# A hybrid attention and state-space layer on eight cores: projections and gate matmuls handed out by generators inside the attention and SSD loops

## The chip, the cores and the metric

The kernel runs on the 8 cores of one Trainium2 chip. Every core runs the same program on its own data. The time is device microseconds of the slowest core, from its first to its last instruction, for one execution of the whole layer.

## The reference, cut to what matters

One decoder layer for 8 prompts of 2048 tokens (one per core) and 128 single new tokens (16 per core). The model width is 1024, attention has 16 query heads and 4 key/value heads of 64 with a window of 128, the state-space branch has 32 heads of 64 with a state of 128 in 4 groups.

```python
h = rms_norm(x, norm_mix)
q, k, v, z, xbc, dt_raw, gates = jnp.split(h @ w_in, IN_SPLITS, axis=-1)
q = rope(rms_norm(q.reshape(b, t, N_HEADS, HEAD_DIM), q_norm), pos)
k = rope(rms_norm(k.reshape(b, t, KV_HEADS, HEAD_DIM), k_norm), pos)
o_attn = window_attention_prompt(q, k, v, attn_sinks)      # softmax with a sink
xc, conv_state = causal_conv(xbc, conv_prev, conv_w, conv_b)   # 4 taps, then silu
xs, Bm, Cm = jnp.split(xc, [D_INNER, D_INNER + SSM_GROUPS * D_STATE], axis=-1)
dt = jax.nn.softplus(dt_raw + dt_bias)
y, h_fin = ssd_scan(xs, dt, A, Bm, Cm, ssm_h0)             # chunks of 128
o_ssm = rms_norm((y + d_skip * xs) * silu(z), ssm_norm)
g_attn, g_ssm = jnp.split(jax.nn.sigmoid(gates), 2, axis=-1)
mixed = g_attn * (o_attn @ w_attn_o) + g_ssm * (o_ssm @ w_ssm_o)
x = x + mixed @ w_out
x = x + jnp.square(jax.nn.relu(rms_norm(x, norm_mlp) @ w_up)) @ w_down
```

## The kernel before

The prompt of a core is walked in 8 tiles of 256 tokens (`do_tile`, two blocks `s` of 128 tokens each), and then one pass with `is_sample` set handles the 16 single tokens. Tiles are numbered 0 to 7 here. Everything of one tile is written out in this order, which I name by letters:

- A: load `xt`, normalize, transpose into `hT` (`norm_to_hT`).
- B: attention, block by block. For each block: 24 matmuls of 512 columns for q, k and v; Square, mean, Sqrt, norm gains and rotary (about a dozen VectorE instructions); transposes into `kT` and `qT`; then four groups `g` of four heads. A group is: 4 score matmuls (`ps<-kT,arena`), the mask added on VectorE (`ps,masks`), Exp on ScalarE, 8 transposes on TensorE, a copy of them on ScalarE, 8 matmuls with the values (`ps<-vaug,arena`), and the division by the sum on VectorE.
- D: for 8 column blocks, `oT` times `w_attn_o` and `hT` times the attention gate weights (8 matmuls of 256 columns each), Sigmoid on ScalarE, and their product into `mixT` on VectorE.
- E1: the projections of the state-space branch: z (4 weight tiles by 2 blocks, 8 matmuls of 512 columns and a Silu each), dt (two small ones with Abs, Exp, Ln), and 24 channel blocks of x, B and C. Such a conv unit is 8 matmuls of 256 columns, Copy and Identity on ScalarE, three taps (`SCALAR_TENSOR_TENSOR`) and two small copies of `hal` on VectorE, and Silu on ScalarE. After the 8th and the 16th of them `xc8` is transposed.
- E2: the SSD scan, two blocks of four groups. A group is: `Rg` on VectorE, two float32 matmuls with `stri_r` on TensorE, Exp on ScalarE, three VectorE products, 8 small matmuls and two of 512 columns, then eight more VectorE instructions that end in `hst`. The last one of a group comes ahead of `Rg` of the next.
- F: for 8 column blocks, `onT` times `w_ssm_o` (16 matmuls), `hT` times the second gate (8 matmuls), Sigmoid, product, sum into `mixT`.
- G: `w_out`, residual and second norm. H and I: the MLP, up and down.

The order of the work is the order of the code. `Sched.add` appends each operation to the list of its engine, and `emit_queue` puts a semaphore wait and then the instruction out in that order, so each engine works strictly through its list. What the code writes first, the engine does first, even where a later instruction could already run. PSUM banks go round by `alloc_ps`. Weights go through a ring of 4 slots (`NSLOT`), in the order of `tile_seq`; `w_done` gives slots back and issues the next loads on the GpSimd queue. In tile 0 weights come as float32 from the inputs, and in later ones as bfloat16 from the scratch tensor `wscr`.

All instructions go through helpers, so the profile gives the helpers' lines: L546 `mm`, L549 `tr`, L552 `tt`, L561 `stt`, L572 `act`, L576 a copy on ScalarE, L578 a copy on VectorE.

Of the kernel before, what the change touches and what calls it, by code (L numbers as in the profile page):

```python
# [63 lines left out]
class Sched:  # L64
# [241 lines left out]
def build_program(do_sample=True, ntile=NTILE, debug=False, stop_after=None, max_ops=None):  # L306
# [7 lines left out]
    with contextlib.ExitStack() as st:  # L314
# [305 lines left out]
        def do_tile(t, is_sample):  # L620
            R = NSMP if is_sample else 128
            nsb = 1 if is_sample else NS
            NTOK = R * nsb
# [32 lines left out]
            for s in range(nsb):
                blk = 16 if is_sample else t * NS + s
# [43 lines left out]

                if not is_sample and t == 0:
                    dbg("q%d" % s, q_r)
                    dbg("k%d" % s, kf)
                    dbg("v%d" % s, vf)
                if not is_sample:
# [22 lines left out]
                    for g in range(4):  # L729
                        smg, ppg, pTg = sm[g % 2], pp[g % 2], pT[g % 2]  # L730
                        bs = alloc_ps(2)
                        for hh in range(4):
# [47 lines left out]
            w_done(3)  # L780
            sg = [carve([128, TT], F32) for _ in range(2)]
            for ct in range(2):
                wao = w_next()
                wga = w_next()
                for j in range(4):
                    cb = ct * 4 + j
                    boa = alloc_ps(1)
                    bga = alloc_ps(1)
                    proj_a(boa, oT, oT.tok(), NTOK, wao, j)
                    proj_a(bga, hT, hT.tok(), NTOK, wga, j)  # L790
                    sgb = sg[cb % 2]
                    act(sgb.ap[:, :NTOK], ps[:, bga, 0:NTOK], AF.Sigmoid, [pstok(bga)], [sgb.tok()])
                    tt("dve", mixT.ap[:, cb, :NTOK], ps[:, boa, 0:NTOK], sgb.ap[:, :NTOK], ALU.mult,
                       [pstok(boa), sgb.tok()], [mixT.tok(cb, cb + 1, 8)])
                w_done(2)

            if stop_after == "D":
                raise StopBuild()
# [497 lines left out]
```

How the kernel before makes its waits and increments, by code:

```python
    def emit_queue(self, q, e, sems_c, sems_d, final_wait=False):  # L196
        for op in self.queues[q]:
            waits_c, waits_d = self.plan[id(op)]
            for (pe_, i) in waits_c:
                e.wait_ge(sems_c[pe_], self.sigcount[pe_][i])
            for d in waits_d:
                e.wait_ge(sems_d[d.dsem], d.dval)
            ins = op.fn(e)
            if op.dma:
                ins.then_inc(sems_d[op.dsem], 16)
            elif op.signal:
                ins.then_inc(sems_c[q], 1)
        if final_wait:
            for key, d in self.dma_last.items():
                e.wait_ge(sems_d[key], d.dval)
```

## Time and profile before

| What | us |
|---|---|
| median of 2 runs | 4636.28 |
| the two runs | 4587.3 and 4685.25 |
| the profiled execution | 4602.99 |
| span of its slowest core (core 6) | 4601.4 |
| spans of all cores | 4570.1 to 4601.4 |
| mean granted TensorE clock | 0.66 of 2.4 GHz |
| starts of the loads of `xt`, tiles 0 to 7 | 35, 660, 1130, 1601, 2075, 2565, 3035, 3502 |
| start of the pass for the single tokens | 3976 |

The profile is read from the slowest core, and times are counted from its first instruction. A steady tile takes 470 to 474 us (tile 4, with the clock at 0.81 in dense stretches, 490), tile 0 takes 625 us, and the pass for the single tokens the last 625 us. The stretches of tile 3 are used below: B 1618.3 to 1724.8, D to 1741.0, z to 1755.8, the rest of E1 to 1842.5, E2 to 1957.3, F to 1990.0.

### The profile page before, as it was taken

What the parts mean: (1) busy time and instruction counts of PE and PEld (TensorE: products, weight loads), DVE (VectorE), ACT (ScalarE), POOL (GpSimd) and SP (SyncE); (2) the same over time, 40 slices, a digit from 0 to 9 for tenths busy, and PEclk for the clock granted to TensorE, in tenths of its full rate; (3) what the DMA queues carried; (4) which work ended last, traced back from release to release, by engine and by line L of the source; (5) the groups of instructions that cost most, each with busy time, mean ns of one, the idle gap of its engine ahead of it and who ended that gap; (6) DMA issues with size and microseconds to landing.
All of it is one profiled execution on the core that took longest, in us unless ns stands there. A gap on an engine that the chain in (4) does not pass through costs nothing.

```text
span 4601.4 us, 40554 instructions; the slowest of 8 cores (4570.1 to 4601.4 us)
## 1 busy us (share of the span) xinstructions
PE 2061.2 (45%) x12764; PEld 1276.6 (28%) x12843; DVE 1796.8 (39%) x3137; ACT 1085.6 (24%) x1993; POOL 217.8 (5%) x382
## 2 busy tenths in 40 slices
PE   2432554337442734283526552554245524654223
PEld 1221323224231423151415231333133313311102
DVE  2154112452345233523363235423543254234783
ACT  1232103321232123212322133223312332101001
POOL 0000000000000100010000000000000000000000
PEclk8765776658575857585656665776567656766556
DMA  4781981206030603051303330243124311704456
GB/s 100 145 167 27 193 201 59 98 26 213 28 128 0 236 29 129 0 192 74 111 18 138 119 111 27 98 141 120 37 78 160 122 37 72 233 24 154 123 146 211
DMA packets 154362, 497.57 MB, mean 108 GB/s; under 512 B 11336, under 2 KB 93224, under 8 KB 106824
## 3 DMA queue, kind: packets, MB, share of 16 engines
q0 software_dynamic: 91168, 387.54, 28.4%
q1 hardware_dynamic: 62984, 107.43, 7.2%
q8 instruction: 107, 1.75, 0.2%
q14 instruction: 103, 0.84, 0.1%
HBM read 468.13 MB, written 74.42 MB: 118 GB/s over the span
## 4 chain that ended last, share of the span: by engine, by line
PE 32%; DVE 29%; ACT 13%; DMA 12%; issue 9%; SPq 4%; DVEq 1%; ACTq 0%; another core or an unknown queue 0%; POOL 0%; POOLq 0%
PE ps L546 28%; DVE arena L552 15%; ACT arena L572 7%; DVE arena L561 6%; PE ps L549 4%; DMA w<-wscr 3%; ACT arena L576 3%; DVE hst L552 2%; SPq L1095 2%; SPq L1097 2%; DVE Rg L552 2%; ACT L572 2%; DMA w<-w_up 1%; DMA xt<-x 1%; DMA w<-w_in 1%
## 5 line engine op out<-in xcount | busy, mean ns | idle before, releaser
L549 PE MATMUL ps<-ident_b,arena 128*128 128x128 bf16 (+1 forms) x1704 | 206.4, 303 | 1136.3 <-ACT arena L572 676.4
L546 PE MATMUL ps<-hT,w 128*128 128x256 bf16 (+1 forms) x4992 | 623.8, 287 | 89.4 <-DMA w<-w_up 34.6
L552 DVE TENSOR_TENSOR arena<-arena 128x256 bf16<-128x256 f32 (+8 forms) x720 | 484.5, 681 | 425.8 <-ACT arena L572 380.4
L546 PEld LDWEIGHTS ps<-hT,w 128*128 128x128 bf16 x4992 | 499.6, 106 | 188.8 <-issue 97.0
L572 ACT ACTIVATE arena<-arena 128x256 bf16<-128x256 f32 (+6 forms) x396 | 209.1, 528 | 1373.7 <-DVE arena L552 604.8
L549 PEld LDWEIGHTS ps<-ident_b,arena 128*128 128x128 bf16 (+1 forms) x1704 | 164.1, 138 | 1202.8 <-issue 1202.8
L572 ACT ACTIVATE arena<-ps 128x256 f32<-128x256 f32 (+5 forms) x614 | 288.5, 471 | 849.3 <-PE ps L546 820.9
L552 DVE TENSOR_TENSOR arena<-ps,arena 128x512 f32<-128x512 f32 (+6 forms) x303 | 204.9, 676 | 412.6 <-ACT arena L572 214.0
L501 POOL DMA_DIRECT2D w<-wscr x336 | 180.7, 538 | 3781.3 <-PE ps L546 3717.6
L546 PE MATMUL ps<-arena 128*128 128x64 bf16 (+3 forms) x768 | 185.6, 387 | 349.4 <-DVE arena L552 176.2
L561 DVE SCALAR_TENSOR_TENSOR arena<-arena,cst_all 128x256 f32<-128x256 f32 x576 | 278.9, 484 | 96.5 <-ACT arena L572 54.5
L546 PE MATMUL ps<-w,hT 128*128 128x512 bf16 (+2 forms) x1105 | 266.8, 403 | 41.7 <-DMA w<-w_in 19.5
L546 PE MATMUL ps<-w,arena 128*128 128x512 bf16 (+1 forms) x1064 | 260.2, 406 | 50.4 <-DMA w<-w_down 29.5
L576 ACT ACTIVATE arena<-ps 128x256 f32<-128x256 f32 (+3 forms) x343 | 202.8, 596 | 151.1 <-PE ps L549 100.2
L546 PE MATMUL ps<-Rg,stri_r 128*128 128x512 f32 x128 | 76.3, 697 | 326.7 <-DVE Rg L552 326.7
L572 ACT ACT_TABLE_LOAD x114 | 146.3, 1283 | 271.5 <-PE ps L546 183.3
L546 PEld LDWEIGHTS ps<-arena 128*128 128x128 bf16 (+1 forms) x768 | 74.5, 148 | 457.6 <-issue 457.0
L546 PE MATMUL ps<-onT,w 128*128 128x256 bf16 (+1 forms) x1152 | 155.7, 294 | 56.5 <-DMA w<-wscr 26.9
L546 PEld LDWEIGHTS ps<-w,hT 128*128 128x128 bf16 (+1 forms) x1136 | 112.3, 108 | 191.7 <-issue 115.9
L546 PEld LDWEIGHTS ps<-w,arena 128*128 128x128 bf16 (+1 forms) x1088 | 110.1, 103 | 198.4 <-issue 100.5
L572 ACT ACTIVATE arena<-xt 128x1024 f32<-128x1024 f32 (+1 forms) x34 | 35.9, 1056 | 536.5 <-DMA xt<-x 331.8
L546 PEld LDWEIGHTS ps<-onT,w 128*128 128x128 bf16 x1152 | 115.6, 109 | 84.8 <-issue 60.4
(101 smaller groups left out, 1756.0 us busy)
## 6 DMA issues: line engine op xcount, KB each, us to landing
w<-wscr POOLq DMA_DIRECT2D x328, 1024.0 KB, 6.4
wscr<-w SPq DMA_DIRECT2D x41, 1024.0 KB
w<-w_in POOLq DMA_DIRECT2D x17, 1024.0 KB, 21.4
hs<-arena SPq DMA_DIRECT2D x16, 1024.0 KB
xt<-x SPq DMA_DIRECT2D x16, 512.0 KB
w<-w_up POOLq DMA_DIRECT2D x8, 1024.0 KB, 33.1
w<-w_down POOLq DMA_DIRECT2D x8, 1024.0 KB, 28.3
yp<-arena SPq DMA_DIRECT2D x16, 512.0 KB
```

The costliest lines, as they stand in the source:

```text
L501: S.add("pool", lambda e: e.dma_start(out=slot.ap[:, :, 0:ncol], in_=scr), reads=[("wscr", j, j + 1)], writes=[slot.tok()], dma=True)
L546: S.add("pe", lambda e: e.matmul(out, lhsT=lhsT, rhs=rhs, start=start, stop=stop), r, w)
L549: S.add("pe", lambda e: e.transpose(out=out, in_=in_, identity=ident), r, w)
L552: S.add(eng, lambda e: e.tensor_tensor(out=out, in0=in0, in1=in1, op=op), r, w)
L561: S.add(eng, lambda e: e.scalar_tensor_tensor(out=out, in0=in0, scalar=scalar, in1=in1, op0=op0, op1=op1), r, w)
L572: S.add("act", lambda e: e.activation(out=out, in_=in_, func=func, **kw), r, w)
L576: S.add("act", lambda e: e.activation(out=out, in_=in_, func=AF.Copy), r, w)
L1095: S.add("sp", lambda e, b=b, Kb=Kb: e.dma_start(out=Kb.ap[0:127, :], in_=I["ck"][b, 1:128, :]), writes=[Kb.tok()], dma=True)
L1097: S.add("sp", lambda e, b=b, Vb=Vb: e.dma_start(out=Vb.ap[0:127, :], in_=I["cv"][b, 1:128, :]), writes=[Vb.tok()], dma=True)
```

## The change

Three pieces of work become generators, each step of which writes out one unit. `ssm_e1` holds E1 (8 z units, 2 dt units, 24 conv units). `dg_gen` holds D (8 units) and, taken out of F, the second gate (8 units with a Sigmoid into the new buffer `sgs`). The attention loop calls `fill(n)`, which takes n units from `ssm_e1`; the SSD loop takes them from `dg_gen`. What is left of E1 after attention is written out before SSD. In the pass for the single tokens nothing is handed out: E1, the decode step of the scan, D and the second gate follow one another.

The projections of q, k and v of both blocks now stand ahead of everything else in B, and their results are copied by ScalarE from PSUM into `raw`, from which Square, gains and the copy of v then read. The three slots of their weights come free there. `tile_seq` follows the new order.

```diff
+            raw = [carve([128, 1536], F32) for _ in range(nsb)]
...
+                cp("act", raw[s].ap[:R, 0:1024], psf(bq, 2)[:R, :], [pstok(bq, 2)], [raw[s].tok()])
+                cp("act", raw[s].ap[:R, 1024:1536], ps[:R, bkv, :], [pstok(bkv)], [raw[s].tok()])
+            w_done(3)
+            if is_sample:
+                fillgen = None
+            else:
+                fillgen, e1b = ssm_e1(t, False, R, nsb, NTOK)
...
-                act(junk.ap[:R, 0:1024], qps, AF.Square, [pstok(bq, 2)], [junk.tok()])
...
+                fill(2)
                 if not is_sample and t == 0:
...
                                kT.ap[:, g, h % 2, :, :].rearrange("p a b -> p (a b)"), True, True,
                                [qT.tok(), kT.tok()], [pstok(bs, 2)])
+                        fill(2)
                         sv = psf(bs, 2).rearrange("p (h k) -> p h k", k=256)
...
                                    [ppg.tok(), ident_b.tok()], [pstok(bt_)])
+                        fill(1)
                         cp("act", pTg.ap, pt, [pstok(bt_)], [pTg.tok()])
...
+            fill(10 ** 6)
+            dgen = dg_gen(NTOK)
...
                             True, True, [stri_r.tok(), Rb.tok()], [pstok(bd_, 2)])
+                    fill(1)
                     act(Eb.ap.rearrange("p a b -> p (a b)"), psf(bd_, 2), AF.Exp, [pstok(bd_, 2)], [Eb.tok()])
...
                        [CT.tok(), hTb.tok(g, g + 1, 4)], [pstok(byi)])
+                    fill(1)
                     tt("dve", t1b.ap.rearrange("p (h d) -> p h d", d=64),
...
+                for ct in range(2):
+                    wgs = w_next()
+                    for j in range(4):
+                        cb = ct * 4 + j
+                        bgs = alloc_ps(1)
+                        proj_a(bgs, hT, hT.tok(), NTOK, wgs, j)
+                        act(sgs.ap[:, cb, :NTOK], ps[:, bgs, 0:NTOK], AF.Sigmoid, [pstok(bgs)],
+                            [sgs.tok(cb, cb + 1, 8)])
+                        if j == 3:
+                            w_done(1)
+                        yield
```

So the units fall as follows in a tile. Block 0 of attention: z, z behind the rotary part; z, z and z in group 0; the same in group 1; dt, dt and a conv unit in group 2; three conv units in group 3. Block 1: two conv units behind the rotary part and three in each group. Six conv units follow attention. In SSD each group of block 0 takes two D units and each group of block 1 two second-gate units.

The changed file has its helpers a few lines further down (`tr` L552, `mm` L549, `tt` L555, `stt` L564, `act` L575, the copies L579 and L581).

The first place is ScalarE in block 1 of attention in tile 0. `arena<-arena 128x1024` is the Exp of a group and `arena<-ps 128x1024` the copy of its transposes. Before:

```order
L572 ACTIVATE arena<-arena 128x1024
L576 ACTIVATE arena<-ps 128x1024
L572 ACTIVATE arena<-arena 128x1024
L576 ACTIVATE arena<-ps 128x1024
L572 ACTIVATE arena<-arena 128x1024
```

The same place now. Copy, Identity (with `cst_all`) and Silu (`arena<-arena 128x256`) are one conv unit:

```order
L579 ACTIVATE arena<-ps 128x256
L575 ACTIVATE arena<-ps,cst_all 128x256
L575 ACTIVATE arena<-arena 128x256
L579 ACTIVATE arena<-ps 128x256
L575 ACTIVATE arena<-ps,cst_all 128x256
L575 ACTIVATE arena<-arena 128x256
L575 ACTIVATE arena<-arena 128x1024
L579 ACTIVATE arena<-ps 128x256
L575 ACTIVATE arena<-ps,cst_all 128x256
L575 ACTIVATE arena<-arena 128x256
L579 ACTIVATE arena<-ps 128x1024
```

Two conv units stand ahead of each Exp, and one between the Exp and the copy.

The second place is VectorE at the same point of the program, now. `COPY` with `hal` and the three taps are one conv unit, and `ps,masks` is the mask of a group:

```order
L581 COPY arena<-hal 128x3
L564 SCALAR_TENSOR_TENSOR arena<-arena,cst_all 128x256 x3
L581 COPY hal<-arena 128x3
L581 COPY arena<-hal 128x3
L564 SCALAR_TENSOR_TENSOR arena<-arena,cst_all 128x256 x3
L581 COPY hal<-arena 128x3
L555 TENSOR_TENSOR arena<-ps,masks 128x1024
L581 COPY arena<-hal 128x3
L564 SCALAR_TENSOR_TENSOR arena<-arena,cst_all 128x256 x3
L581 COPY hal<-arena 128x3
L555 TENSOR_TENSOR small<-ps,esink 128x4
```

The mask used to stand directly behind the division of the group before; now both units' taps are ahead of it.

The third place is TensorE at the start of SSD, block 0, now. `Rg,stri_r` are the two matmuls that the Exp of a group needs, `arena 128x64` the eight small ones:

```order
L549 MATMUL ps<-Rg,stri_r 128x512 x2
L549 MATMUL ps<-oT,w 128x256 x8
L549 MATMUL ps<-hT,w 128x256 x8
L549 MATMUL ps<-arena 128x64 x8
L549 MATMUL ps<-hTb,arena 128x512
L549 MATMUL ps<-oT,w 128x256 x8
L549 MATMUL ps<-hT,w 128x256 x8
L549 MATMUL ps<-arena 128x512
```

Before, the `oT,w` and `hT,w` rows stood in D. On ScalarE each group of SSD now reads, with the 128x256 rows being Sigmoids and the first 128x1024 the Exp:

```order
L575 ACTIVATE arena<-ps 128x256
L575 ACTIVATE arena<-ps 128x1024
L575 ACTIVATE arena<-ps 128x256
L575 ACTIVATE arena,small<-arena 128x512
L579 ACTIVATE hTb<-hst 128x512
```

A Sigmoid stands ahead of the group's Exp and another behind it, where before no Sigmoid stood in SSD.

## Rows read from the trace of the kernel before

**Rows 1.** The page's chain that ended last, by engine.
```profile
PE 32%; DVE 29%; ACT 13%; DMA 12%; issue 9%; SPq 4%; DVEq 1%; ACTq 0%; another core or an unknown queue 0%; POOL 0%; POOLq 0%
```

**Rows 2.** Busy time by stretch, tile 3: window, length, engines, clock, DMA.
```profile
1618.30:1724.80 106.50, 39.32 (x249) 22.91 (x249) 36.63 (x57) 30.96 (x35) 1.59 (x3) 0.56 0.08 30
1724.80:1741.00 16.20, 16.14 (x128) 13.58 (x130) 2.97 (x7) 3.96 (x8) 1.38 (x3) 0.87 0.33 131
1741.00:1755.80 14.80, 14.09 (x78) 6.48 (x79) 0.42 (x1) 5.80 (x10) 2.71 (x5) 1.00 0.76 258
1755.80:1842.50 86.70, 26.64 (x231) 22.87 (x227) 41.73 (x125) 35.69 (x85) 4.23 (x8) 0.68 0.27 103
1842.50:1957.30 114.80, 27.25 (x147) 14.63 (x150) 68.76 (x97) 30.24 (x45) 0.00 (x0) 0.50 0.00 0
1957.30:1990.00 32.70, 25.54 (x192) 20.48 (x194) 6.80 (x16) 4.35 (x9) 3.17 (x6) 0.84 0.30 112
```

**Rows 3.** Timeline of one attention group in tile 3: start, length, engine, operation.
```profile
1648.58 1.04 PE L546 MATMUL ps<-kT,arena 128*128 128x256 bf16 x4
...
1649.80 1.22 DVE L552 TENSOR_TENSOR arena<-ps,masks 128x1024 f32<-128x1024 f32 x1
1651.12 1.06 ACT L572 ACTIVATE arena<-arena 128x1024 bf16<-128x1024 f32 x1 [3.09 <-DVE arena L552]
...
1652.32 1.01 PE L549 MATMUL ps<-ident_b,arena 128*128 128x128 bf16 x8 [2.69 <-ACT arena L572]
1653.43 1.02 ACT L576 ACTIVATE arena<-ps 128x1024 bf16<-128x1024 bf16 x1 [1.25 <-PE ps L549]
...
1655.00 1.04 PE L546 MATMUL ps<-kT,arena 128*128 128x256 bf16 x4
```

**Rows 4.** Timeline of one conv unit in E1 of tile 3.
```profile
1770.06 0.42 ACT L572 ACTIVATE arena<-arena 128x256 bf16<-128x256 f32 x1 [1.91 <-DVE hal L578]
1770.38 0.36 ACT L576 ACTIVATE arena<-ps 128x256 f32<-128x256 f32 x1
...
1773.11 0.42 ACT L572 ACTIVATE arena<-arena 128x256 bf16<-128x256 f32 x1 [1.91 <-DVE hal L578]
```

**Rows 5.** Timeline of one SSD group in tile 3.
```profile
1913.54 1.22 DVE L552 TENSOR_TENSOR Rg<-tri_f,dA 128x1024 fp32r<-128x1024 f32 x1
...
1914.91 1.19 PE L546 MATMUL ps<-Rg,stri_r 128*128 128x512 f32 x2 [6.10 <-DVE Rg L552]
1916.20 1.02 ACT L572 ACTIVATE arena<-ps 128x1024 bf16<-128x1024 f32 x1 [1.79 <-PE ps L546]
...
1918.77 0.59 PE L546 MATMUL ps<-arena 128*128 128x64 bf16 x8 [2.66 <-DVE arena L552]
...
1919.88 1.49 DVE L552 TENSOR_TENSOR arena<-ps,arena 128x512 f32<-128x512 f32 x2 [0.47 <-PE ps L546]
...
1924.94 1.22 DVE L552 TENSOR_TENSOR Rg<-tri_f,dA 128x1024 fp32r<-128x1024 f32 x1
```

**Rows 6.** Groups by line, one whole steady tile (1613.95 to 2088.3): table loads.
```profile
L572 ACT ACT_TABLE_LOAD x13 | 16.7, 1283 | 29.3 <-PE ps L546 20.3 <-DVE arena L552 5.3 <-DVE hal L578 1.9
```

**Rows 7.** Timeline of TensorE in F of tile 3.
```profile
1957.29 3.57 PE L546 MATMUL ps<-onT,w 128*128 128x256 bf16 x16 [2.66 <-DVE onT L552]
...
1964.36 1.91 PE L546 MATMUL ps<-onT,w 128*128 128x256 bf16 x16
...
1973.88 1.10 PE L546 MATMUL ps<-onT,w 128*128 128x256 bf16 x8 [3.25 <-DMA w<-wscr]
1976.98 1.86 PE L546 MATMUL ps<-hT,w 128*128 128x256 bf16 x8 [2.00 <-DMA w<-wscr]
```

**Rows 8.** Groups by line, 140 to 600 (tile 0): TensorE's waits for weights.
```profile
L546 PE MATMUL ps<-hT,w 128*128 128x256 bf16 x576 | 90.8, 330 | 53.8 <-DMA w<-w_up 34.6 <-DMA w<-w_in 17.6 <-DVE hT L552 1.7
L546 PE MATMUL ps<-w,hT 128*128 128x512 bf16 (+1 forms) x78 | 21.9, 449 | 19.7 <-DMA w<-w_in 19.5 <-issue 0.2
L546 PE MATMUL ps<-onT,w 128*128 128x256 bf16 x128 | 19.0, 310 | 12.5 <-DMA w<-w_ssm_o 9.9 <-DVE onT L552 2.7
```

More of the change, by code:

```diff
@@ L90 @@
     n_ops = 0
+    phase = "setup"
     def add(self, eng, fn, reads=(), writes=(), dma=False):
@@ L96, in add @@
         op = Op(eng, fn, dma)
+        op.phase = self.phase
         cd = op.cdeps
@@ L623, in do_tile @@
             NTOK = R * nsb
+            S.phase = "A" + str(t) + ("s" if is_sample else "")
             ar_reset()
@@ L663, in do_tile, with fill @@
                 proj_b(bkv, hT, htok, s, R, wkv, 512)
-                qps = psf(bq, 2)[:R, :]
-                kps = ps[:R, bkv, 0:256]
-                vps = ps[:R, bkv, 256:512]
-                act(junk.ap[:R, 0:1024], qps, AF.Square, [pstok(bq, 2)], [junk.tok()])
-                act(junk.ap[:R, 1024:1280], kps, AF.Square, [pstok(bkv)], [junk.tok()])
+                cp("act", raw[s].ap[:R, 0:1024], psf(bq, 2)[:R, :], [pstok(bq, 2)], [raw[s].tok()])
[5 more added lines that the diff above has]
+                fillgen, e1b = ssm_e1(t, False, R, nsb, NTOK)
+            def fill(n):
+                if fillgen is None:
+                    return
+                for _ in range(n):
+                    try:
+                        next(fillgen)
+                    except StopIteration:
+                        return
+            for s in range(nsb):
+                blk = 16 if is_sample else t * NS + s
+                rtok = raw[s].tok()
+                qps = raw[s].ap[:R, 0:1024]
+                kps = raw[s].ap[:R, 1024:1280]
+                vps = raw[s].ap[:R, 1280:1536]
+                act(junk.ap[:R, 0:1024], qps, AF.Square, [rtok], [junk.tok()])
+                act(junk.ap[:R, 1024:1280], kps, AF.Square, [rtok], [junk.tok()])
                 S.add("dve", lambda e: e.tensor_reduce(out=ss20.ap[:R, :],
@@ L779, in do_tile @@
                 raise StopBuild()
[L780 to L798, printed above, removed]
-            ar_reset()
-            ssm_branch(t, is_sample, R, nsb, NTOK)
+            S.phase = "E" + str(t) + ("s" if is_sample else "")
+            if is_sample:
+                ar_reset()
+                fillgen, e1b = ssm_e1(t, True, R, nsb, NTOK)
+            fill(10 ** 6)
+            dgen = dg_gen(NTOK)
+            if is_sample:
+                ssm_sample(R, e1b["sz"], e1b["dtv"])
+                for _ in dgen:
+                    pass
+            else:
+                ar["o"] = 0
+                ssd_prompt(t, e1b, dgen, b_end)
+                for _ in dgen:
+                    pass
             if stop_after == "E":
                 raise StopBuild()
+            S.phase = "F" + str(t) + ("s" if is_sample else "")
             ar_reset()
-            sgf = [carve([128, TT], F32) for _ in range(2)]
             tg = [carve([128, TT], F32) for _ in range(2)]
@@ L949, in ssm_branch, with ssd_prompt, fill @@
+            return gen(), bufs
+        def ssd_prompt(t, e1b, dgen, b_end):
+            sz, dtv, xs_tok, BT, CT = e1b["sz"], e1b["dtv"], e1b["xs_tok"], e1b["BT"], e1b["CT"]
+            def fill(n):
+                for _ in range(n):
+                    try:
+                        next(dgen)
+                    except StopIteration:
+                        return
+            S.phase = "E2_" + str(t)
             dA = dA_p
@@ L962, in ssm_branch @@
             junk2 = carve([128, 512], F32)
+            assert ar["o"] <= b_end, ("SSD scratch overlaps SSM projection buffers", ar["o"], b_end)
             for s in range(NS):
```

183 lines of the change are left out of this document (107 added, 76 removed).

## The prediction

> **What bounds the kernel now.** I first read the chain that ended last. No engine carries it: TensorE has 32%, VectorE 29%, ScalarE 13% [rows 1]. Then I cut one steady tile, tile 3 (473.7 us from its load of x to the next), into its stretches [rows 2]. The reader should see two kinds. In D and z TensorE is busy nearly all the time. In attention (106.5 us: TensorE busy 39.3, VectorE 36.6, ScalarE 31.0), in the rest of E1 (86.7 us) and in SSD (114.8 us) no engine is busy for more than six tenths. There the time is a relay: one engine works, the others wait for it.
>
> The timelines show the relay. An attention group takes 6.42 us from score matmul to score matmul, with the mask at +1.22, Exp at +2.54, transposes at +3.74 and their copy at +4.85 [rows 3]. A conv unit takes 3.05 us, from Silu to Silu; 2.73 of it lie between its Copy and its Silu, and the Silu waits for VectorE [rows 4]. An SSD group takes 11.40 us: float32 matmuls at +1.37, Exp at +2.66, small matmuls at +5.23, the first product that needs them at +6.34 [rows 5].
>
> So there is idle time in all of these, which the change wants to fill. Whether it does hangs on one thing: the lists are in order. A unit placed between two steps of a relay overlaps with it only on an engine that does not have to run the next step behind it. The order rows say that here it does. Both conv units' taps are ahead of the mask on VectorE, both Silus ahead of Exp on ScalarE, and a conv unit is itself a ScalarE-VectorE-ScalarE relay. In SSD a Sigmoid that waits for 16 matmuls is ahead of the Exp. The relays are therefore laid end to end, and table loads come in addition.
>
> **Table loads.** A steady tile has 13 of them at 1.283 us [rows 6]. The idle time of 29.3 us before them, with releasers, shows that a load starts only when the wait of the instruction behind it is over, so it is on the path. The stretches of before show that Exp, Silu, Sigmoid and Sqrt each needed a load after another of these, while Copy and Identity needed none. Counted on the new order: attention block 0 has 9 (one Silu under the rotary part, two in each of four groups), block 1 has 10, each SSD block 11 (one for the first Exp, three in group 0, two in each other, one Sqrt), and F and G none. That is 41 in place of 13, so 28 more, 36 us per tile.
>
> The Trainium skill ("ScalarE: Activation LUTs", What ACT_TABLE_LOAD costs) says to batch activations by table set and puts a switch at 1.28 us for the load and 1.38 us for a drain, 2.66 together. The load agrees with the 1283 ns of [rows 6]. The drain would be a result of its own and is among the rivals.
>
> **The change part by part, for a steady tile.** TensorE's pace has two ends. 16 matmuls of 256 columns took 3.57 us at the lower clock level and 1.91 at the upper [rows 7]; less the tail that overlaps the next group that is 3.4 and 1.75. I call this D; a z unit has as many columns and costs the same. Half of it, p, is 1.7 or 0.85. The lower end of each range below has all added pieces at the upper level, the upper end all at the lower.
>
> 1. *Projections of q, k, v moved ahead.* Block 0 now waits for those of block 1 too, which block 1 saves later. Added are the copies into raw, of which a 1024-wide one takes 1.02 us [rows 3]. 0 to 4 us; I take 2.
> 2. *Two z units behind the rotary part.* TensorE and ScalarE do them while VectorE is busy with rotary. 8 units took 14.8 us [rows 2], 1.85 each, so -3.7. If that cover failed it would be 0.
> 3. *Two groups with z units.* Hand-offs of 0.1 to 0.2 are read from [rows 3]. The new relay: scores 0.9, two z units, 0.2, Silu 0.6 (z's 5.80 less a load, by 8, [rows 2]), load 1.3, Exp to transposes 1.2, transposes 0.85, a z unit, 0.2, load 1.3, Silu 0.55, copy to next scores 1.57. That is 8.7 + 3D = 13.9 to 18.9, against 6.42 + 3 x 1.85 = 12.0. +1.9 to +6.9 each. The long burst should lift the clock midway; I take 4.5 each, 9.
> 4. *The group with dt, dt and a conv unit.* By the same walk +2.5 to +3.5; I take 3.
> 5. *Five groups with three conv units.* Scores 0.9, p, 0.2, then a whole unit 3.05, then 2.7 until VectorE is free, mask 1.3, load 1.3, 1.2, transposes 0.85, p, 0.2, Copy to Silu 2.73, load 1.3, 0.35, and 1.57. That is 17.65 + 2p = 19.35 to 21.05, against 6.42 + 3 x 3.05 = 15.6. +3.8 to +5.5 each; I take 4.7, so 23.5. What is queued behind: the mask behind two units' taps on VectorE, the copy of the transposes behind the third unit's Silu on ScalarE, and the value matmuls wait for that copy. The two conv units behind rotary and the six after attention cost what they did.
> 6. *The Exp load of each block's first group* was paid before too, outside the 6.42: -2.6.
>
> Attention and E1 together: 2 - 3.7 + 9 + 3 + 23.5 - 2.6 = **+31** (19 to 42.5).
>
> 7. *SSD block 0, two D units a group.* The first: TensorE is free at 2.4, then D, 0.1, Sigmoid 0.4 (3.96 less a load, by 7, [rows 2, 6]), load 1.3, where Exp stood at 2.66: 1.56 + D. The second starts 0.8 behind the small matmuls at 5.23; then D, 0.1, load 1.3, Sigmoid 0.4, 0.1, product into mixT 0.42 (2.97 / 7, [rows 2]), where the product stood at 6.34: 2.0 + D. Together 7.1 to 10.4. I take the middle, 8.8: the first 16 matmuls of F ran at the lower level and later ones at the upper [rows 7], and D units are of that size. Four groups and one more load at group 0: **+36.5** (29.7 to 42.9).
> 8. *SSD block 1, two second-gate units a group.* The first delays Exp by 1.56 + p, 2.4 to 3.3. The second is off the path, because no VectorE work waits for it; its cover is the 5 us of products behind. I take 3: 4 x 3 + 1.3 = **+13.3** (10.9 to 14.5).
> 9. *D as a stretch is gone:* **-16.2** [rows 2].
> 10. *F.* Without its gate matmuls it is 8 x 1.75, 1.6 for a start at the lower level and 3 for the end, 18.7. Its waits of 3.25 and 2.00 us for weights [rows 7] go, since all four w_ssm_o tiles fit the ring and load during SSD. **-14** (-13 to -15) from 32.7.
>
> Sum: 31.2 + 36.5 + 13.3 - 16.2 - 14 = **+50.8 us** a tile (28.4 to 70.7). The 28 added loads are 36 of these; about five of them are hidden.
>
> *Tile 0* has the same, but TensorE's waits for the first weights shrink, since they now arrive during attention: 19.5 + 17.6 us of w_in and 9.9 of w_ssm_o [rows 8], less the 5.2 already in point 10, is 41.8. So +9. The waits for w_up stay. The pass for the single tokens has the same work in another order: 0.
>
> Total: 7 x 50.8 + 9 = 365 us on the profiled execution's 4603, **4968 us**. That execution lies 33 us under the median of 4636, between the two runs shown; I do not correct for it.
>
> **Rivals.**
>
> *The clock rises and stays.* The SSD stretch runs at 0.50, attention at 0.56 [rows 2]. If the added matmuls hold the clock at the upper level through both, every added piece is at its lower end (28.4), and the old TensorE pieces of the relays halve too: about 1 us in each of 8 attention groups and 0.9 in each of 8 SSD groups, 15 us. Then a tile costs +13, tile 0 about -28, and the total is 4670 us: not slower by what can be told. It decides only if the level holds nearly everywhere. For it: D and z, where TensorE has no gaps, got 0.87 and 1.00 [rows 2]. Against: the conv units of E1 keep TensorE 31% busy and get 0.68 [rows 2], and between the bursts of SSD the VectorE products stay. The Trainium skill ("TensorE: Matmul & The Clock Gate", HAM oscillation) says that gaps of this sort drop the clock again, in line with that 0.68.
>
> *The units really fill the gaps.* If order did not hold them up, VectorE would bound a conv group: about 2 us of its own work and three times 1.74 (41.73 / 24, [rows 2]), 7.2 in place of 15.6. Five of these save 42, the z groups 11, and with 3.7, D's 16.2 and F's 14 a tile would lose 87 us: 8 x 87 off 4603 is 3907 us. The idle time of [rows 2] speaks for it, the order rows against.
>
> *Each switch costs 2.66 us.* Some 23 of the added loads are on the path, 1.38 more each: 8 x 32 = 254, so 5220 us. Against it: in [rows 6] nothing but the load is seen, and an activation follows directly.
>
> **How the numbers follow.** Forecast 0.80, clock 0.10, gaps filled 0.06, dear switches 0.04. The forecast's own range is 4603 + 7 x 28.4 - 13 = 4790 to 4603 + 7 x 70.7 + 29 = 5127. I lower the bottom to 4740, since a hidden load or two a group would bring that, and leave the cases of both other signs outside. A difference under 2% can't be told from none: 4543 to 4729. So slower 0.84, same 0.10, faster 0.06.
>
> **What would show it.** In the changed profile: 41 table loads a tile, some 338 in all; conv groups of about 20 us from score to score; SSD groups of about 20 us in block 0 and 14.5 in block 1; F under 20 us; a steady tile of about 525 us; busy time of TensorE hardly changed and its share of the span down. I am wrong if an attention group with three conv units takes under 16 us, or if the granted clock in SSD is above 0.8.

## The result and the profile after

| | before | after |
|---|---|---|
| median of the runs, us | 4601.39 (4585.61 to 4685.25, 10 runs) | 5028.7 (5020.03 to 5110.45, 11 runs) |
| profiled execution, us | 4602.99 | 5015.49 |
| its span (slowest core), us | 4601.4 | 5013.9 |
| ratio, 95% interval | | 1.0939 (1.0891 to 1.0988) |

The changed kernel is slower by 9.4%. The prediction was 4968 us, in a range of 4740 to 5127. In some executions of every kernel the cores of one die show a lower granted clock and the time is longer; the ratios and the prices below leave such runs out (5110.45 here, 4755.13 and 4503.86 among the experiments).

From the page of after: the busy time of the engines with their instructions (PEld is TensorE's loading of weights), the chain that ended last, and the table loads.

```profile
PE 2248.3 (45%) x12747; PEld 1368.4 (27%) x12843; DVE 1790.6 (36%) x3137; ACT 1402.2 (28%) x2250; POOL 218.7 (4%) x382
...
PE 35%; DVE 27%; ACT 19%; DMA 8%; issue 8%; SPq 2%; DVEq 1%; ACTq 0%; another core or an unknown queue 0%; POOL 0%; POOLq 0%
...
L575 ACT ACT_TABLE_LOAD x337 | 432.4, 1283 | 737.8 <-PE ps L549 512.0
```

Against [rows 1], ScalarE's share of the chain rises from 13% to 19% and DMA's falls from 12% to 8%. There are 337 loads where 338 were expected; before had 114.

Seven steady tiles take 526 to 535 us each (before: 468 to 474, and 490 for tile 4). Tile 3 lies at 1742.8 to 2274.4: 531.6 us, against 473.7 before. Behind the load of x and its norm (18.0 us) its stretches are, in order: attention with the projections; the six conv units left; SSD; F. The columns are those of [rows 2].

```profile
1760.80:1981.50 220.70, 87.61 (x505) 53.13 (x506) 67.64 (x151) 84.48 (x126) 6.76 (x12) 0.61 0.14 53
1981.50:2001.80 20.30, 7.81 (x50) 5.85 (x48) 10.39 (x31) 7.77 (x19) 1.06 (x2) 0.67 0.29 105
2001.80:2174.10 172.30, 66.29 (x335) 41.45 (x341) 71.76 (x105) 59.49 (x79) 3.19 (x6) 0.58 0.10 37
2174.10:2191.40 17.30, 15.81 (x128) 13.36 (x130) 6.81 (x16) 0.00 (x0) 2.12 (x4) 0.90 0.35 125
```

| part of tile 3, us | before | after | difference | predicted |
|---|---|---|---|---|
| attention, z and E1 | 208.0 [rows 2] | 241.0 | +33.0 | +31 |
| SSD | 114.8 | 172.3 | +57.5 | +49.8 |
| D | 16.2 | gone | -16.2 | -16.2 |
| F | 32.7 | 17.3 | -15.4 | -14 |
| sum | | | +58.9 | +50.8 |

The whole tile is 57.9 longer, so the parts leave 1.0 over. In the attention stretch no engine is busy for more than four tenths of 220.7 us, although a tile's z, dt and 18 of its 24 conv units were put there to fill it.

One attention group with three conv units, from its score matmuls at 1911.76 to those of the next at 1932.97. It stands in the timeline so (start, length, engine, operation, and in brackets the idle time before and what ended it):

```profile
1911.76 1.04 PE L549 MATMUL ps<-kT,arena 128*128 128x256 bf16 x4
...
1920.33 1.22 DVE L555 TENSOR_TENSOR arena<-ps,masks 128x1024 f32<-128x1024 f32 x1
1920.44 0.42 ACT L575 ACTIVATE arena<-arena 128x256 bf16<-128x256 f32 x1 [1.92 <-DVE hal L581]
1921.63 1.28 ACT L575 ACT_TABLE_LOAD   x1 [0.77 <-DVE arena L555]
1922.92 1.06 ACT L575 ACTIVATE arena<-arena 128x1024 bf16<-128x1024 f32 x1
...
1924.12 1.01 PE L552 MATMUL ps<-ident_b,arena 128*128 128x128 bf16 x8 [8.56 <-ACT arena L575]
...
1929.68 1.28 ACT L575 ACT_TABLE_LOAD   x1 [1.91 <-DVE arena L564]
1930.98 0.42 ACT L575 ACTIVATE arena<-arena 128x256 bf16<-128x256 f32 x1
1931.30 1.01 ACT L579 ACTIVATE arena<-ps 128x1024 bf16<-128x1024 bf16 x1
...
1932.97 1.04 PE L549 MATMUL ps<-kT,arena 128*128 128x256 bf16 x4
```

It takes 21.2 us. The mask, which stood at +1.22 in [rows 3], is at +8.57: it waits behind the taps of two units. The Exp is at +11.16 instead of +2.54. The copy of the transposes is ready to go at 1925.1 and starts at 1931.3, behind the third unit's Silu. TensorE waits 8.56 us for the Exp in the middle. These are the steps that the prediction named.

One SSD group of block 0, from its float32 matmuls at 2028.68 to the next ones at 2050.26:

```profile
2028.68 1.19 PE L549 MATMUL ps<-Rg,stri_r 128*128 128x512 f32 x2 [8.19 <-DVE Rg L555]
...
2029.68 1.93 PE L549 MATMUL ps<-oT,w 128*128 128x256 bf16 x8
...
2031.40 1.91 PE L549 MATMUL ps<-hT,w 128*128 128x256 bf16 x8
2033.41 0.38 ACT L575 ACTIVATE arena<-ps 128x256 f32<-128x256 f32 x1 [5.29 <-PE ps L549]
2033.81 1.28 ACT L575 ACT_TABLE_LOAD   x1
...
2035.11 1.02 ACT L575 ACTIVATE arena<-ps 128x1024 bf16<-128x1024 f32 x1
...
2038.48 1.91 PE L549 MATMUL ps<-oT,w 128*128 128x256 bf16 x8
...
2040.19 1.46 PE L549 MATMUL ps<-hT,w 128*128 128x256 bf16 x8
...
2041.72 1.28 ACT L575 ACT_TABLE_LOAD   x1 [5.59 <-PE ps L549]
...
2043.85 1.48 DVE L555 TENSOR_TENSOR arena<-ps,arena 128x512 f32<-128x512 f32 x2
...
2050.26 1.19 PE L549 MATMUL ps<-Rg,stri_r 128*128 128x512 f32 x2 [8.62 <-DVE Rg L555]
```

It takes 21.6 us against 11.40 in [rows 5]. From the float32 matmuls to Exp it is 6.43 us, before 1.29; from Exp to the first product that needs the small matmuls 8.74, before 3.68. The four groups of block 0 are 23.3, 21.6, 22.0 and 32.8 long (the last one with the change of block), those of block 1 16.4, 14.9 and 14.9.

### The profile page after: what moved, and what is told of

It reads as the page before. It is cut to its first block, busy times and chain, and to the rows that moved or that the text cites. A ratio compares the mean times of both kernels' runs of the same rounds, so it can differ in the third digit from the quotient of the medians.

```text
span 5013.9 us, 39886 instructions; the slowest of 8 cores (4996.4 to 5013.9 us)
## 1 busy us (share of the span) xinstructions
PE 2248.3 (45%) x12747; PEld 1368.4 (27%) x12843; DVE 1790.6 (36%) x3137; ACT 1402.2 (28%) x2250; POOL 218.7 (4%) x382
## 4 chain that ended last, share of the span: by engine, by line
PE 35%; DVE 27%; ACT 19%; DMA 8%; issue 8%; SPq 2%; DVEq 1%; ACTq 0%; another core or an unknown queue 0%; POOL 0%; POOLq 0%
PE ps L549 31%; DVE arena L555 14%; ACT arena L575 8%; ACT L575 7%; DVE arena L564 5%; PE ps L552 4%; ACT arena L579 3%; DVE Rg L555 1%; DVE hst L555 1%; DMA w<-wscr 1%; DMA w<-w_up 1%; DMA xt<-x 1%; DMA w<-w_down 1%; SPq L1176 1%; SPq L1178 1%
## 5 line engine op out<-in xcount | busy, mean ns | idle before, releaser
L549 PE MATMUL ps<-hT,w 128*128 128x256 bf16 (+1 forms) x4992 | 816.1, 335 | 72.9 <-DMA w<-w_up 37.5
L552 PE MATMUL ps<-ident_b,arena 128*128 128x128 bf16 (+1 forms) x1704 | 202.8, 299 | 1097.9 <-ACT arena L575 626.4
L555 DVE TENSOR_TENSOR arena<-arena 128x256 bf16<-128x256 f32 (+8 forms) x720 | 484.6, 681 | 526.2 <-ACT arena L575 483.1
L549 PEld LDWEIGHTS ps<-hT,w 128*128 128x128 bf16 x4992 | 581.9, 124 | 264.5 <-issue 98.9
L575 ACT ACTIVATE arena<-arena 128x256 bf16<-128x256 f32 (+8 forms) x430 | 234.4, 545 | 897.8 <-DVE small L1310 242.6
L552 PEld LDWEIGHTS ps<-ident_b,arena 128*128 128x128 bf16 (+1 forms) x1704 | 161.4, 136 | 1157.3 <-issue 1157.3
L549 PE MATMUL ps<-arena 128*128 128x64 bf16 (+3 forms) x760 | 180.6, 385 | 475.9 <-DVE arena L555 301.0
L575 ACT ACTIVATE arena<-ps 128x256 f32<-128x256 f32 (+5 forms) x508 | 239.2, 473 | 475.4 <-PE ps L549 460.0
L579 ACT ACTIVATE arena<-ps 128x256 f32<-128x256 f32 (+4 forms) x360 | 224.7, 629 | 423.1 <-PE ps L549 402.9
L564 DVE SCALAR_TENSOR_TENSOR arena<-arena,cst_all 128x256 f32<-128x256 f32 x576 | 278.7, 484 | 107.8 <-ACT arena L575 64.8
L549 PE MATMUL ps<-w,hT 128*128 128x512 bf16 (+3 forms) x1112 | 286.0, 417 | 14.9 <-DMA w<-wscr 11.2
L549 PE MATMUL ps<-w,arena 128*128 128x512 bf16 (+1 forms) x1064 | 251.1, 396 | 54.7 <-DMA w<-w_down 36.1
L555 DVE TENSOR_TENSOR arena<-ps,arena 128x512 f32<-128x512 f32 (+5 forms) x231 | 175.9, 762 | 175.2 <-PE ps L549 136.6
L575 ACT ACTIVATE arena<-xt 128x1024 f32<-128x1024 f32 (+1 forms) x34 | 35.9, 1057 | 710.8 <-DMA xt<-x 327.5
L549 PE MATMUL ps<-Rg,stri_r 128*128 128x512 f32 x128 | 76.2, 696 | 343.2 <-DVE Rg L555 343.2
L549 PEld LDWEIGHTS ps<-arena 128*128 128x128 bf16 (+1 forms) x768 | 77.8, 153 | 557.6 <-issue 553.3
L581 DVE COPY arena<-hal 128x3 f32<-128x3 f32 x192 | 32.9, 171 | 549.0 <-ACT arena L579 542.8
L549 PE MATMUL ps<-vaug,arena 128*128 128x65 bf16 x512 | 37.8, 238 | 324.9 <-ACT arena L579 324.9
L549 PEld LDWEIGHTS ps<-w,hT 128*128 128x128 bf16 (+1 forms) x1136 | 116.7, 112 | 167.6 <-issue 89.3
L549 PEld LDWEIGHTS ps<-w,arena 128*128 128x128 bf16 (+1 forms) x1088 | 107.9, 100 | 195.8 <-issue 81.4
```

The source lines that it names most:

```text
L549: S.add("pe", lambda e: e.matmul(out, lhsT=lhsT, rhs=rhs, start=start, stop=stop), r, w)
L552: S.add("pe", lambda e: e.transpose(out=out, in_=in_, identity=ident), r, w)
L555: S.add(eng, lambda e: e.tensor_tensor(out=out, in0=in0, in1=in1, op=op), r, w)
L564: S.add(eng, lambda e: e.scalar_tensor_tensor(out=out, in0=in0, scalar=scalar, in1=in1, op0=op0, op1=op1), r, w)
L575: S.add("act", lambda e: e.activation(out=out, in_=in_, func=func, **kw), r, w)
L579: S.add("act", lambda e: e.activation(out=out, in_=in_, func=AF.Copy), r, w)
```

## Experiments

The kernel before ran beside each on the same chip. Its medians there were 4600.22 (3 runs) for the first four, 4589.56 (7 runs) for the next two and 4605.47 (7 runs) for the last three. The changed kernel did not run beside them; its 5028.7 is from the table above. "After" is the changed kernel.

**Fills in attention only.** All units of `dg_gen` are written out ahead of SSD, as a stretch.

```diff
             dgen = dg_gen(NTOK)
+            for _ in dgen:
+                pass
             ssd_prompt(t, e1b, dgen, b_end)
```

> The changed kernel with all D and second-gate units written out ahead of SSD; the fills in attention stay. Relay theory (units are laid end to end with the steps they stand ahead of): SSD goes back from 172 to 115 us a tile, D comes back as a stretch of 16 and the second gate as one of 8, so a tile loses 33 us: 5014 - 8 x 33 = 4750 us. Rival (the loss sits in attention alone, or in something common such as the weight ring): above 4950 us.

Measured: 4745.36 us (4722.9 to 4767.82, 2 runs), ratio 1.0282 (1.0079 to 1.0484). That is 5 us from the expectation. The two runs are 45 us apart, too few to say whether the kernel is 2% over before, but the difference to the changed kernel is far larger than that. Most SSD groups are back at 11.4 to 11.6. So the fills in SSD are worth 5028.7 - 4745.4 = 283 us, 35 a tile.

**Fills in SSD only.** The attention loop's calls take nothing, so E1 follows attention as a stretch.

```diff
-                if fillgen is None:
+                if fillgen is None or n < 3:
```

> The changed kernel with no unit handed out in attention; all of E1 follows attention, the fills in SSD stay. Relay theory: attention, z and E1 go back from 241 us a tile to 208 and 2 for the moved projections, 31 less: 5014 - 8 x 31 = 4766 us. Rival (only SSD matters): above 4950 us.

Measured: 4798.6 us (4777.99 to 4819.21, 2 runs), ratio 1.0397 (1.0198 to 1.0596), 33 us over the expectation, and the lower of the two runs is 12 over it. The fills in attention are worth 5028.7 - 4798.6 = 230 us, 29 a tile. The two experiments' losses against before, 145 and 198, do not add up to the 427 of the change: 84 us are missing. What both have is the projections ahead, the second gate out of F (F is 15.4 us a tile shorter in the table above), and other waits for the weights of tile 0. So, if the two fills simply add up, this part gains some 84 us. Each of the two medians rests on two runs 40 to 45 us apart, so the 84 is good to some tens of us only, and the part was not run by itself.

**One set of tables.**

```diff
-                        act(sgb.ap[:, :NTOK], ps[:, bga, 0:NTOK], AF.Sigmoid, [pstok(bga)], [sgb.tok()])
+                        act(sgb.ap[:, :NTOK], ps[:, bga, 0:NTOK], AF.Tanh, [pstok(bga)], [sgb.tok()])
```

(The second gate's Sigmoid and all Silus likewise.)

> The changed kernel with Tanh in place of Silu and Sigmoid for z, the conv units and both gates, so the computation is another one, but lengths and order are the same and Tanh needs no load after Exp. Relay theory with loads on the path: about 9 table loads a tile in place of 41, some 80 in all, 27 of the 32 that go are on the path at 1.29 us: 5014 - 280 = 4734 us. Rival 1 (loads are hidden in waits): 5014 us. Rival 2 (a switch costs 2.66 us): near 4440 us.

Measured: 4690.61 us (a second run took 4755.13), 338 us under after and 43 under the expectation. The groups by line over its whole span have 72 loads in place of 337:

```profile
L575 ACT ACT_TABLE_LOAD x72 | 92.4, 1283 | 167.4 <-DVE hal L581 75.6 <-PE ps L549 43.8 <-DVE arena L564 15.8
```

338 / 265 is 1.28 us a load, the length of a load, but not all of it is loads. In the second z group of tile 3 the first 16 z matmuls take 3.62 us in place of 5.56, so part of the gain is TensorE at a higher clock. The groups in which TensorE's pace hardly matters give the price more cleanly: a conv group of attention, from score matmuls to score matmuls, is 18.65 long in place of 21.21, which is 2.56 for two loads, and the SSD groups of block 1, with one load fewer, are 13.5 long in place of 14.9. So the loads were mostly on the path, at the price of the load. The run is still 90 us over before, with 72 loads where before has 114, so the loads alone do not make the loss.

**SSD units at the end of a group.** Both calls stand behind the copy into `hTb`.

```diff
-                    fill(1)
                     act(Eb.ap.rearrange("p a b -> p (a b)"), psf(bd_, 2), AF.Exp, [pstok(bd_, 2)], [Eb.tok()])
...
-                    fill(1)
                     tt("dve", t1b.ap.rearrange("p (h d) -> p h d", d=64),
...
+                    fill(2)
```

> The changed kernel with both SSD units of a group written behind the last instruction of the group, where TensorE has about 6 us free, in place of ahead of Exp and of the first product. Relay theory (the place decides): a group of block 0 goes from 22 to 15.5 us (11.4, two products of 0.43, a load of 1.3 before Exp, and 2 x 3.4 of TensorE that outlast its gap), one of block 1 from 15 to 12.7, so 35 us a tile: 4735 us. Rival (TensorE's work or clock in SSD costs this wherever it stands): within 50 us of 5014.

Measured: 4764.1 us (4747.73 to 4780.46, 2 runs), ratio 1.0322 (1.0135 to 1.0509): 265 us back, 29 short of the expectation. The units are the same; only their place in the lists differs. The groups of block 0 in tile 3 are 14.8, 15.8 and 15.9 long in place of 23.3, 21.6 and 22.0, and those of block 1 11.6, 12.9 and 12.9. Here the D units do fill a gap: TensorE does them while VectorE is busy with its products. The first and the third of the four rows of eight in the third group:

```profile
1924.69 1.91 PE L549 MATMUL ps<-oT,w 128*128 128x256 bf16 x8
...
1927.61 1.04 PE L549 MATMUL ps<-oT,w 128*128 128x256 bf16 x8
```

Two things came along with the place. The 32 matmuls of a group now stand in one burst, whose first eight take 1.91 us and whose last sixteen 1.04 for eight, the two levels of the clock (1.2 and 2.4 GHz); all 32 take 4.8 us, where the two bursts of 16 in the group shown above took 3.6 and 3.2. And there are 305 loads in place of 337, because the first group of a block no longer has a Sigmoid ahead of its Exp; at 1.28 each that is up to 41 of the 265 us.

**The kernel before, with each conv Silu behind the next unit's Copy and Identity.**

```diff
+            pend = []
...
+                    if pend:
+                        pend.pop()()
...
+                    def fin(c=c, accb=accb):
...
+                    pend.append(fin)
```

(`fin` holds the Silu and what follows it; `pend.pop()()` writes it out.)

> The kernel before, with the Silu of a conv unit (and the transposes behind the 8th and 16th) written behind the Copy and Identity of the next unit; nothing else moves. Relay theory: a unit falls from 3.05 us to what VectorE needs, about 2.0, so 24 units save 24 us a tile: 4601 - 8 x 24 = 4410 us. Rival (the stretch is bound by TensorE or by the weights): no change, 4600 us.

Measured: 4415.01 us (4413.86 to 4420.52, 3 runs; a fourth took 4503.86), 5 us from the expectation, ratio 0.9612 (0.9579 to 0.9645). ScalarE in E1 now:

```profile
1698.81 0.42 ACT L572 ACTIVATE arena<-arena 128x256 bf16<-128x256 f32 x1 [1.05 <-DVE hal L578]
...
1699.13 0.37 ACT L576 ACTIVATE arena<-ps 128x256 f32<-128x256 f32 x1
...
1699.39 0.56 ACT L572 ACTIVATE arena<-ps,cst_all 128x256 f32<-128x256 f32 x1
...
1701.06 0.42 ACT L572 ACTIVATE arena<-arena 128x256 bf16<-128x256 f32 x1 [1.11 <-DVE hal L578]
```

A unit takes 2.25 us from Silu to Silu where [rows 4] have 3.05. 24 units of 0.8 in 8 tiles are 154 of the 174 us. The idle time in E1 was there to be had, by an order within the unit, not by putting units elsewhere.

**Fills off the path.** The changed kernel, with four z units behind each rotary part and none in the groups of attention; the conv Silu one unit later; one unit at the end of each SSD group, made of a D unit and a second-gate unit, with both gates by Tanh, which needs no load after Exp, as the timeline below shows (sigmoid(x) is 0.5 (1 + tanh(x/2)); the 0.5 goes into the residual).

```diff
-                fill(2)
+                fill(4)
...
-                        fill(2)
...
-                        fill(1)
...
+                    fill(1)
...
+                        act(sgb.ap[:, :NTOK], ps[:, bga, 0:NTOK], AF.Tanh, [pstok(bga)], [sgb.tok()], scale=0.5)
+                        stt("dve", mixT.ap[:, cb, :NTOK], sgb.ap[:, :NTOK], 1.0, ps[:, boa, 0:NTOK], ALU.add, ALU.mult,
+                            [pstok(boa), sgb.tok()], [mixT.tok(cb, cb + 1, 8)])
...
-                tt("dve", xt.ap[:R, s, :], xt.ap[:R, s, :], psf(bo2, 2)[:R, :], ALU.add,
+                stt("dve", xt.ap[:R, s, :], psf(bo2, 2)[:R, :], 0.5, xt.ap[:R, s, :], ALU.mult, ALU.add,
```

> A version built on what the relay theory says: q, k, v of both blocks first, four z units behind each rotary part and no unit in an attention group; Silu of a conv unit one unit later; in SSD one D and one second-gate unit behind the end of each group, with Tanh in place of Sigmoid (sigmoid(x) = (1 + tanh(x/2)) / 2, the halves taken up in the residual sum), so that no load comes before the group's Exp. Relay theory: a tile of 473.7 loses 14.8 (z) - 2, 23 (conv), 16.2 (D), 15.4 (F), and gains 3.4 for eight products: 410 us, so about 4090 us. Rival (TensorE's bursts outlast the gaps at the lower clock, and the relays stretch): 4250 us or more.

Measured: 4110.54 us (4095.9 to 4137.68, 4 runs), ratio **0.8962** (0.8911 to 0.9012), 0.5% from the expectation. This beats both kernels. Several things changed at once; the conv Silu alone gave 174 of the 479 us, and the last experiment prices the tables. A steady tile is some 413 us long and has about 11 loads (89 in all). An SSD group in its timeline:

```profile
2085.95 0.71 PE L549 MATMUL ps<-Rg,stri_r 128*128 128x512 f32 x2 [4.18 <-DVE Rg L555]
2086.75 1.02 ACT L575 ACTIVATE arena<-ps 128x1024 bf16<-128x1024 f32 x1 [2.45 <-PE ps L549]
...
2090.55 1.91 PE L549 MATMUL ps<-hT,w 128*128 128x256 bf16 x8
...
2092.26 1.75 PE L549 MATMUL ps<-oT,w 128*128 128x256 bf16 x8
...
2096.61 0.37 ACT L575 ACTIVATE arena<-ps 128x256 f32<-128x256 f32 x1
...
2098.90 1.19 PE L549 MATMUL ps<-Rg,stri_r 128*128 128x512 f32 x2 [4.02 <-DVE Rg L555]
```

The group is 12.95 us long with 24 added matmuls in it, 1.6 more than in [rows 5] without any. They run beside VectorE's products. The Tanh at 2096.61 has no load ahead of it, and none is left in the group.

**D units with one `oT` matmul in place of eight.** The two experiments on SSD left open at which level of TensorE's clock the D units are paid.

```diff
-                        proj_a(boa, oT, oT.tok(), NTOK, wao, j)
+                        mm(ps[:, boa, 0:NTOK], wao.ap[:, 0, j * 128:(j + 1) * 128], oT.ap[:, 0, 0:NTOK], True, True,
+                            [oT.tok(), wao.tok()], [pstok(boa)])
```

> The changed kernel with 7 of the 8 matmuls of oT by w_attn_o left out of each D unit (the attention part of the output is then another one), to price TensorE's pieces on the path in SSD. If the D units are paid at the lower clock level, 7 x 0.213 = 1.49 us go per unit, 8 units a tile, 8 tiles: 95 us, so 4919 us. If at the upper level, 48 us, so 4966 us. If they are hidden, 5014 us.

Measured: 4952.4 us (4935.13 to 4967.59, 4 runs), ratio 1.0738 (1.0665 to 1.081): 76 us under after. The expectation's 4919 and 4966 count from 5014; from 5028.7 they are 4934 and 4981, and the measured time lies between them, nearer to the first. The groups show it more sharply. Those of block 0 in tile 3 are shorter by 3.0, 2.6 and 3.0, which is 1.3 to 1.5 a unit, and from the first to the last float32 matmuls of SSD a tile takes 135.3 us in place of 146.3, 1.4 a unit. Seven of eight matmuls are 1.49 at the lower level and 0.74 at the upper. So the D units are paid nearly in full at the lower level. The third of these groups is 19.04 long, where after has 22.0:

```profile
2008.52 1.19 PE L549 MATMUL ps<-Rg,stri_r 128*128 128x512 f32 x2 [8.18 <-DVE Rg L555]
...
2027.56 1.19 PE L549 MATMUL ps<-Rg,stri_r 128*128 128x512 f32 x2 [8.18 <-DVE Rg L555]
```

**Attention units at the end of a group.** The three units of a group stand together behind it.

```diff
-                        fill(2)
...
-                        fill(1)
...
+                        fill(3)
```

> The changed kernel with the three units of an attention group written behind the last instruction of the group in place of ahead of the mask and of the copy. Relay theory (a conv unit is itself a relay of ScalarE and VectorE, so at the end of a group it still stands ahead of the next mask and Exp, and two loads stay on the path): a group with conv units falls only from 21.2 to 18.5 us, one with z units by about 2, some 19 us a tile: 4860 us. Rival (the place decides as it does in SSD, and the units vanish in the gaps): 4766 us, or less.

Measured: 4864.23 us (4858.03 to 4866.57, 4 runs), ratio 1.0544 (1.0466 to 1.0622), 4 us from the expectation and 164 us under after. From the last float32 matmuls of a tile to the first of the next it is 363 us in place of 383, and SSD is as long as in after. The number of loads is the same 337. From mask to mask (1838.38 to 1856.93) a group with three conv units is 18.55 long, where the expectation had 18.5. The relay of 6.42, three units of 3.05 and two loads of 1.28 laid end to end are 18.1, so the conv units still overlap with hardly anything; the gain is what the groups no longer wait for.

**Fills off the path, with Sigmoid.** The gates by Sigmoid again, and 0.0 and 1.0 in place of the two scalars, so all else stands.

```diff
-                        act(sgb.ap[:, :NTOK], ps[:, bga, 0:NTOK], AF.Tanh, [pstok(bga)], [sgb.tok()], scale=0.5)
+                        act(sgb.ap[:, :NTOK], ps[:, bga, 0:NTOK], AF.Sigmoid, [pstok(bga)], [sgb.tok()])
```

> The version with the fills off the path, with Sigmoid again in place of Tanh, so that each SSD group loads a table before its Exp (on the path) and one before its Sigmoid (in ScalarE's idle time). A load costs 1.283 us and nothing more: 8 x 1.29 = 10.3 us a tile, 82 in all, 4190 us. Rival (a switch costs 2.66 us): 4280 us. Rival (no cost): 4110 us.

Measured: 4259.42 us (4251.75 to 4289.38, 4 runs), ratio 0.9248 (0.9181 to 0.9315). It is 149 us over the kernel with Tanh, not the expected 80, and near what the rival of 2.66 us a switch gave. (The two ran on different chips, on which the kernel before differed by 16 us, so some 15 of the 149 may be the chip's.) Read by its time alone the run would speak for that rival. Its timeline speaks against it:

```profile
2112.00 0.63 ACT L579 ACTIVATE hTb<-hst 128x512 bf16<-128x512 f32 x1 [0.80 <-DVE hst L555]
2112.63 1.28 ACT L575 ACT_TABLE_LOAD   x1
2113.93 0.38 ACT L575 ACTIVATE arena<-ps 128x256 f32<-128x256 f32 x1
...
2114.42 0.42 DVE L564 SCALAR_TENSOR_TENSOR mixT<-arena,ps 128x256 bf16<-128x256 f32 x1 [2.57 <-ACT arena L575]
2114.76 1.22 DVE L555 TENSOR_TENSOR Rg<-tri_f,dA 128x1024 fp32r<-128x1024 f32 x1
...
2116.23 1.19 PE L549 MATMUL ps<-Rg,stri_r 128*128 128x512 f32 x2 [4.94 <-DVE Rg L555]
2117.51 1.28 ACT L575 ACT_TABLE_LOAD   x1 [2.92 <-PE ps L549]
2118.80 1.02 ACT L575 ACTIVATE arena<-ps 128x1024 bf16<-128x1024 f32 x1
```

Two loads are in the group, and both are on the path. The Sigmoid's load holds up the product into `mixT`, and behind that product on VectorE stands `Rg`, with which the next group begins. Then the Exp's load comes. Each takes 1.28 and the activation starts 0.01 to 0.02 after it. There are 201 loads against 89, and 149 / 112 is 1.33 us a load. In tile 3 an SSD group takes 15.8 us where it took 13.1 with Tanh, 2.7 for its two loads. The expectation's 80 us are 64 loads; I had taken one of the two in each group as covered, and it is not.

The Trainium skill ("ScalarE: Activation LUTs", What ACT_TABLE_LOAD costs) adds a drain of 1.38 us to every switch. The trace has no room for it on either side of the loads above, and the 265 loads taken away by one set of tables gave at most 1.28 us each, not 2.66. What it says of the load itself, 1.283, agrees.

## Why the prediction was right, and where not

The direction and the mechanism held. The lists are in order, the units and the relays are laid end to end, and the loads come in addition. The sum per tile was +50.8; tile 3 is +57.9.

*Points 1 to 6* (attention and E1, +31) measured +33. The groups with z units are 17.8 and 15.5 long, mean 16.7, where point 3 has 16.5. The two conv groups of block 1 that hold no transposes of `xc8` are 21.2 and 21.0 where point 5 took 20.3 out of 19.35 to 21.05. Moving the units to the end of the group gave 164 us back, 20 a tile, so most of this is the price of the place.

*Points 7 and 8* (SSD, +49.8) measured +57.5, and their size is the step that failed. I took the middle of the two clock levels for the D units, since the first 16 matmuls of F ran at the lower and later ones at the upper. With both points at their lower-level ends the sum is 42.9 + 14.5 = 57.4, which is what stands there. In the timeline above the first 16 matmuls take 3.6 us and the second 16 3.2, and the run with the short D unit gives 1.3 to 1.5 a unit. F has no gaps between its matmuls and SSD has 4 to 8 us after each burst. I had read the level of a long burst off a stretch without gaps and should have kept it for a stretch like it. A sign of being right that I had named failed with it: TensorE's busy time was to stay, with a smaller share of the span. It went from 2061.2 us before to 2248.3 for the same matmuls, and the share stayed at 45%.

*Points 9 and 10* measured -16.2 and -15.4 (predicted -16.2 and -14). The waits for weights in F are gone.

*Loads.* 41 in tile 3 and 337 in all, where 41 and 338 were counted. The groups by line for tile 3 of after, to be held against [rows 6]:

```profile
L575 ACT ACT_TABLE_LOAD x41 | 52.6, 1283 | 89.5 <-PE ps L549 63.7 <-DVE arena L564 11.5 <-DVE hal L581 9.4
```

Where a group shows the price of a load by itself it is 1.28 to 1.41 us (two in a conv group, one in an SSD group of block 1), so few are hidden. How many of the 28 are was not counted; the prediction had five.

*Tile 0* was predicted at +9 and is about +27 (652 us from its load of x to the next, against 625). The waits for w_in and w_ssm_o went as predicted, but others grew in their place. Waits of TensorE in tile 0, by the groups by line of after:

```profile
L549 PE MATMUL ps<-hT,w 128*128 128x256 bf16 x576 | 112.8, 377 | 39.5 <-DMA w<-w_up 37.5 <-DVE hT L555 1.6 <-DVE arena L555 0.4
L549 PE MATMUL ps<-w,arena 128*128 128x512 bf16 x125 | 41.3, 500 | 36.3 <-DMA w<-w_down 36.1 <-issue 0.2
L549 PE MATMUL ps<-w,mixT 128*128 128x512 bf16 x31 | 11.4, 538 | 12.6 <-DMA w<-w_out 12.6
```

Before, the waits for w_up, w_down and w_out were 34.6 [rows 8], 29.5 and 6.4. So 16 of the 41.8 us came back at later weights. I had dropped the first waits without asking where the next ones would be.

The profiled execution is 47 us over the forecast of 4968. The missed 18 of tile 0 and 2 that the single-token pass gained leave 31 for seven steady tiles, 4 to 5 each: tile 3, at 7 over its forecast, is one of the longer ones.

*The rivals.* The clock did not rise and stay: SSD is at 0.58. The conv and D units filled no gap of their groups. A switch costs its load and nothing more that the traces show.

## What to carry to other kernels

Put filler work behind the last instruction of a relay's round, not between two of its steps: on engines whose lists are in order, the same units in the same loop cost 33 us a tile more in one place than in another (265 us in 8 tiles, up to 41 of them for four table loads a tile that the first place adds). Before moving work, see for each instruction what stands behind it on its engine, and count the table loads of the new order, both ways of each pair. When a time agrees with a rule's price, read the number of events off the trace before believing the rule.

## What the runs showed that I had not expected

In SSD the granted clock of the whole stretch rose from 0.50 to 0.58, yet of the 24 rows of eight added matmuls in tile 3, 22 took 1.88 to 1.93 us, the lower level, and the other two 1.46 and 1.14. The same SSD group, cut into its bursts and gaps (start to end, length, busy time by engine, granted clock):

```profile
2028.70:2033.40 4.70, 4.62 (x18) 2.76 (x18) 0.00 (x0) 0.00 (x0) 0.00 (x0) 0.50 0.00 0
2033.40:2037.70 4.30, 0.03 (x1) 0.06 (x2) 1.79 (x4) 2.69 (x3) 0.00 (x0) 0.50 0.00 0
2037.70:2041.70 4.00, 3.94 (x25) 2.66 (x26) 0.62 (x1) 0.00 (x0) 0.53 (x1) 0.58 0.01 4
2041.70:2045.90 4.20, 0.00 (x0) 0.00 (x0) 2.29 (x4) 1.67 (x2) 0.53 (x1) 0.83 0.85 295
2045.90:2050.30 4.40, 0.04 (x1) 0.07 (x1) 3.83 (x6) 1.36 (x3) 0.00 (x0) 0.50 0.49 196
```

The clock is up, at 0.83, in a gap in which TensorE does nothing. It rose at the end of the second burst and was down again when the next began. A mean clock of a stretch therefore says nothing on the speed of its matmuls unless the raise falls on them; their own durations do. With the units at the end of the group the raise did fall on them: the group shown there has a granted clock of 0.76, and its last matmuls take 1.04 for eight. The Trainium skill ("TensorE: Matmul & The Clock Gate", HAM oscillation) tells of bursts that start slow after every wait for a DMA. Here the gaps are no DMA waits but the steps of the other two engines, and the bursts start slow all the same, at 1.91 us for eight matmuls.
